# Modulation tiles of a hybrid SSM / attention / expert block moved between stages, and GpSimd's share of the expert weight split removed

### Which function is being tuned?

```python
c_act = jax.nn.silu(c)                                            # one vector of 1024
ada = einsum('bd,lde->lbe', c_act, ada_w) + ada_b                 # 2 layers x 6 x 1024; kv_ada: 2 x 1024 more
for i in range(2):
    sh_m, sc_m, g_m, sh_f, sc_f, g_f = split(ada[i], 6)
    h = modulate(rmsnorm(x, norm_mix_pre[i]), sh_m, sc_m)
    if i == 0:
        y = s5_mixer(h, ...)             # u = h @ w_in; scan; y = gelu(..); z = y @ w_out; z[:, :D] * sigmoid(z[:, D:])
    else:
        k, v = mla_shared_kv(x, c_act, kv_ada_w, kv_ada_b, ...)   # modulated with the kv_ada vectors
        y = mla_attend(h, k, v, ...)                              # 8 heads, causal, 256 positions, then @ w_o
    x = x + g_m * rmsnorm(y, norm_mix_post[i])
    h = modulate(rmsnorm(x, norm_ffn_pre[i]), sh_f, sc_f)
    y = swiglu(h, ...) if i == 0 else moe_swiglu(h, ...)          # d_ff 2816; 8 experts, top 2, 3584 wide
    x = x + g_f * rmsnorm(y, norm_ffn_post[i])
```

### Which lines change?

The third and fourth tile of the output projection are loaded directly behind the first two, and the batches of modulation tiles are cut anew: the third batch is only 24 to 27, the fourth 12 to 17 (behind the FFN), the fifth 18 to 23 (in attention). Tile 24 is multiplied behind the second projection tile, 25 behind the fourth, 26 and 27 behind the gates' product. Behind the FFN the norm is turned ahead of the fourth batch's columns. In attention the scores of two steps ahead stand behind the turning of the current probabilities. GpSimd no longer computes `w_lo` quarters; VectorE does all.

```diff
--- before.py
+++ after.py
@@ -73,11 +73,11 @@
 
 
 
-ADA_BATCHES = [[0, 1, 2, 3], [4, 5, 6, 7, 8, 9, 10, 11], [12, 13, 14, 15, 24, 25, 26, 27], [16, 17, 18, 19],
-               [20, 21, 22, 23]]
+ADA_BATCHES = [[0, 1, 2, 3], [4, 5, 6, 7, 8, 9, 10, 11], [24, 25, 26, 27], [12, 13, 14, 15, 16, 17],
+               [18, 19, 20, 21, 22, 23]]
 ADA_ORDER = [t for batch in ADA_BATCHES for t in batch]
 ADA_AT = [sum(map(len, ADA_BATCHES[:i + 1])) for i in range(len(ADA_BATCHES))]
-ADA_COLS = [0, 1, 3, 4, 5]
+ADA_COLS = [0, 1, 2, 3, 4]
 
 ACT_PAD, DVE_PAD = 20, 25
 MAGIC = 12582912.0
@@ -116,9 +116,7 @@
     tiles = [("ada", t, WCOLS, t) for t in range(4)]
     tiles += [("w_in", i, WCOLS, i) for i in range(2)]
     tiles += [("ada", t, WCOLS, 2 + t % 2) for t in range(4, 12)]
-    tiles += [("w_out", i, WCOLS, i) for i in range(2)]
-    tiles += [("ada", t, WCOLS, 2 + t % 2) for t in range(12, 16)]
-    tiles += [("w_out", i, WCOLS, i) for i in range(2, 4)]
+    tiles += [("w_out", i, WCOLS, i) for i in range(4)]
     mixed = [("ada", t, WCOLS, 4 + i % 3) for i, t in enumerate(range(24, 28))]
     late = [("ffn_" + kind, g, WCOLS // (1 + (kind == "dn" and 2 * g + 2 > F_GROUPS)))
             for kind, g in tile_order(F_GROUPS)]
@@ -683,10 +681,12 @@
             swiglu("f", TB, F_GROUPS, f_hi, f_sg, ffn_tile, Q_FFN, 0)
             squares("ffn0p", psum[:, 4 * BANK:6 * BANK], cols(hsT, 0, D), "quarter_used", Q_EXP,
                     psum[:, 6 * BANK:8 * BANK])
-            squares("mix1", cols(x, 0, D), cols(xn, 0, D), "residual_pool", 2, then=lambda: ada_rows(3, 3))
+            squares("mix1", cols(x, 0, D), cols(xn, 0, D), "residual_pool", 2)
             normed("mix1")
+            ada_rows(3, 3)
             act.wait_ge(S("modulation"), 2)
             modulate("mix1", 24, A_KV, hsT)
+            act.wait_ge(S("modulation"), 3)
             modulate("mix1", 16, 48 + A_SHM, hT)
 
 
@@ -799,27 +799,13 @@
 
             modulation(1, ((8, A_SCF, V_FFNPRE),), ((0, A_GM, V_MIXPOST), (1, A_GF, V_FFNPOST)))
             residual_sum(0)
-            modulation(2, ((16, 48 + A_SCM, V_MIXPRE + 8), (24, A_KV + 8, V_KVNORM)), ())
+            modulation(2, ((24, A_KV + 8, V_KVNORM),), ())
             residual_sum(1)
-            modulation(3, (), ((2, 48 + A_GM, V_MIXPOST + 8),))
+            modulation(3, ((16, 48 + A_SCM, V_MIXPRE + 8),), ((2, 48 + A_GM, V_MIXPOST + 8),))
             modulation(4, ((32, 48 + A_SCF, V_FFNPRE + 8),), ((3, 48 + A_GF, V_FFNPOST + 8),))
             residual_sum(2)
             pool.wait_ge(S("logits"), 2)
             pool.memset(acc[:, :], 0.0).then_inc(S("acc_zeroed"), 1)
-
-            pool.wait_ge(S("items_ready"), 1)
-            n_items = pool.value_load(reg_i[0:1, 0:1], min_val=EXPERTS, max_val=ITEMS)
-
-            with pool.Fori(0, ITEMS) as j:
-                with pool.If(j < n_items):
-
-                    for i in range(2, 4):
-                        qn = Q_EXP + 4 + i
-                        pool.wait_ge(S("w_hi"), qn + 1 + j * E_QUARTERS)
-                        pool.tensor_tensor(w_lo[qn % 4][:, :], tile(N0 + 1, i * QUARTER, QUARTER), w_hi[qn % 4][:, :],
-                                           ALU.subtract).then_inc(S("w_lo_pool"), 1)
-                with pool.Else():
-                    pool.nop()
 
 
         @block.vector
@@ -1172,13 +1158,9 @@
                 if blocks_ == 1:
                     part("gu", 0)
                     gated_result(j)
-                    part("gu", 1, 0, 2)
+                    part("gu", 1)
                     add_result(j)
                     turned_places(j)
-                    dve.wait_ge(S("w_lo_pool"), 2 * (j + 1))
-                    dve.nop().then_inc(S("w_lo"), 2)
-                    dve.wait_ge(S("w_lo"), q0 + 8 + j * E_QUARTERS)
-                    dve.nop().then_inc(S("tile_used"), 1)
                     product(0)
                     item_places(j + 1)
                 else:
@@ -1210,9 +1192,10 @@
             mean_root("ffn0p", D)
             residual("ffn0p", y_, cols(zz, 0, D), hsT)
             normed("mix1")
-            ada_cols(3, 1)
             dve.wait_ge(S("modulation"), 2)
             modulate("mix1", 24, A_KV, hsT)
+            ada_cols(3, 4)
+            dve.wait_ge(S("modulation"), 3)
             modulate("mix1", 16, 48 + A_SHM, hT)
 
 
@@ -1449,9 +1432,11 @@
 
         @block.tensor
         def _(pe):
-            def turned(tag, src):
+            def turned(tag, src, rows=None):
 
                 for k in range(KD):
+                    if rows is not None and k == 6:
+                        pe.wait_ge(S("ada_rows"), rows)
                     for b in range(TB):
                         if k == 0:
                             pe.wait_ge(*((S("normed"), NORMED[tag]) if b == 0 else
@@ -1659,11 +1644,9 @@
             ada(1, 7, 11)
             y(1)
             y(2)
+            y(3)
+            ada_turn(1, 5)
             pe.wait_ge(S("ada_rows"), 2)
-            ada(2, 7, 12)
-            y(3)
-            ada(2, 7, 13)
-            ada_turn(1, 5)
 
             for i in range(4):
                 if i == 1:
@@ -1672,10 +1655,10 @@
                 if i >= 2:
                     pe.wait_ge(S("z_gated"), TB * (i - 1))
                 up_product(Q_OUT + 4 * i, Z_BANKS[i % 2], s_hi, s_lo, T, 0, 0 if i == 0 else None)
-                ada(2, 7, *((14,), (15, 24), (25,), (26,))[i])
+                ada(2, 7, *((), (24,), (), (25,))[i])
             pe.wait_ge(S("z_gated"), 4 * TB)
             gates(1, 4)
-            ada(2, 7, 27)
+            ada(2, 7, 26, 27)
             turned("ffn0", xn)
 
             def swiglu(tag, blocks_, groups, x_hi, x_lo, width, h_, h_hi, h_lo, q0, j):
@@ -1740,14 +1723,15 @@
 
             swiglu("f", TB, F_GROUPS, s_hi, s_lo, T, f_h, f_hi, f_lo, Q_FFN, 0)
             ada(3, 3, *ADA_BATCHES[3])
-            ada_turn(3, 1)
-            pe.wait_ge(S("ada_cols"), ADA_COLS[3])
-            turned("mix1", xn)
+            turned("mix1", xn, rows=4)
+            ada_turn(3, 4)
 
 
             for tag, src, name, done, width, b0 in (("kv", hsT, "dkv", "ckr", KVLORA + ROPE, 6),
                                                     ("mix1", hT, "dq", "cq_", QLORA, 4)):
                 n = AT[name, 0]
+                if tag == "mix1":
+                    pe.wait_ge(S("ada_cols"), ADA_COLS[3])
                 modulated(tag)
                 tile_wait(pe, n)
                 for b in range(TB):
@@ -1863,11 +1847,11 @@
             pe.wait_ge(S("modulation"), 3)
             gates(2, 6)
             for s in range(len(STEPS)):
+                ada(4, 6, *((), (18,), (19,), (20,), (), (22,))[s])
+                turn_probs(s)
                 if s + 2 < len(STEPS):
                     scores(s + 2)
-                if s >= 1:
-                    ada(4, 6, ADA_BATCHES[4][min(s - 1, 3)], ks=range(KD) if s < 4 else range(4 * (s - 4), 4 * (s - 3)))
-                turn_probs(s)
+                ada(4, 6, *((), (), (), (), (21,), (23,))[s])
                 if s == 0:
                     pe.wait_ge(S("gate_row"), 2)
                 attend(s)
```

### What does the profiler show before the change?

The page is one execution under the profiler, slowest core; times in us unless marked ns, Lnnn a source line. Parts: engine busy times, 40 slices in busy tenths (PEclk is TensorE's granted clock), DMA queues, the critical chain, the costliest instruction groups (busy, mean ns, idle before and its releaser), DMA issues.

```text
span 1651.4 us, 24317 instructions
## 1 busy us (share of the span) xinstructions
PE 1551.7 (94%) x8374; PEld 1203.8 (73%) x8374; DVE 1250.0 (76%) x1630; ACT 1014.6 (61%) x1278; POOL 69.4 (4%) x36
## 2 busy tenths in 40 slices
PE   4999679999999879999999999999999999999996
PEld 2766457888665467887887887887887887887885
DVE  7973254555424179989989989989988998998997
ACT  4604354444322148877877877777877886876884
POOL 0000010000000010010001001001001001001000
PEclk9999899999998979999999999999999999999999
DMA  9675874443650818897987997897987987897860
GB/s 400 252 316 196 354 314 190 161 178 137 245 204 1 356 57 349 358 355 304 376 343 303 368 364 298 354 377 287 377 350 286 381 363 304 350 373 300 350 254 25
DMA packets 34018, 475.26 MB, mean 288 GB/s; under 512 B 4016, under 2 KB 4144, under 8 KB 4912
## 3 DMA queue, kind: packets, MB, share of 16 engines
q1 hardware_dynamic: 33968, 474.57, 72.5%
HBM read 473.51 MB, written 1.05 MB: 287 GB/s over the span
## 4 chain that ended last, share of the span: by engine, by line
PE 89%; DVE 4%; issue 2%; ACT 1%; DMA 1%; ACTq 0%; DVEq 0%; SPq 0%
PE psum L1505 24%; PE psum L1507 23%; PE psum L1506 23%; PE psum L1917 2%; PE psum L1471 2%; PE psum L1702 2%; PE psum L1884 2%; PE psum L1560 1%; PE psum L1755 1%; DVE hT L1423 1%; PE psum L1775 1%; PE psum L1939 1%; PE psum L1598 1%; DMA ring<-in_ada 1%; PE psum L1495 1%
## 5 line engine op out<-in xcount | busy, mean ns | idle before, releaser
L1084 DVE TENSOR_TENSOR w_lo<-ring,w_hi 128x1024 fp32r<-128x1024 f32 x738 | 901.0, 1244 | 191.9 <-ACT w_hi L565 167.6
L565 ACT ACTIVATE w_hi<-ring 128x1024 fp32r<-128x1024 f32 x754 | 794.1, 1065 | 276.7 <-PE psum L1507 269.6
L1505 PE MATMUL psum<-w_hi,xe_hi 128*128 128x512 f32 x896 | 359.1, 401 | 12.8 <-DVE w_lo L1084 6.7
L1506 PE MATMUL psum<-w_hi,xe_lo 128*128 128x512 f32 x896 | 355.2, 396 | 0.0
L1507 PE MATMUL psum<-w_lo,xe_hi 128*128 128x512 f32 x896 | 355.0, 396 | 0.0
L1505 PEld LDWEIGHTS psum<-w_hi,xe_hi 128*128 128x128 f32 x896 | 168.9, 188 | 61.3 <-DVE w_lo L1084 13.0
L1507 PEld LDWEIGHTS psum<-w_lo,xe_hi 128*128 128x128 f32 x896 | 168.9, 188 | 40.9
L1506 PEld LDWEIGHTS psum<-w_hi,xe_lo 128*128 128x128 f32 x896 | 169.0, 189 | 39.1
L1505 PE MATMUL psum<-w_hi,e_hi 128*128 128x512 f32 x448 | 185.5, 414 | 0.0
L1507 PE MATMUL psum<-w_lo,e_hi 128*128 128x512 f32 x448 | 177.5, 396 | 0.0
L1506 PE MATMUL psum<-w_hi,e_lo 128*128 128x512 f32 x448 | 176.9, 395 | 0.0
(11 more groups left out here) (332 smaller groups left out, 1430.9 us busy)
## 6 DMA issues: line engine op xcount, KB each, us to landing
ring<-in_e_gu SPq DMA_DIRECT2D x112, 2048.0 KB, 9.4
ring<-in_e_dn SPq DMA_DIRECT2D x56, 2048.0 KB, 7.8
ring<-in_ada SPq DMA_DIRECT2D x28, 2048.0 KB, 11.3
ring<-in_ffn_gu SPq DMA_DIRECT2D x11, 2048.0 KB, 12.4
ring<-in_ffn_dn SPq DMA_DIRECT2D x5, 2048.0 KB, 7.8
ring<-in_w_out SPq DMA_DIRECT2D x4, 2048.0 KB, 9.7
ring<-in_w_in SPq DMA_DIRECT2D x2, 2048.0 KB, 16.3
ring<-in_wo SPq DMA_DIRECT2D x2, 2048.0 KB, 10.8
```

Of the source, the lines that this page charges most:

```text
L565: act.activation(w_hi[qn % 4][:, :], tile(n, i * QUARTER, QUARTER), ACT.Copy).then_inc(S("w_hi"), 1)
L1084: ins = dve.tensor_tensor(w_lo[qn % 4][:, :], tile(n, i * QUARTER, QUARTER), w_hi[qn % 4][:, :], ALU.subtract)
L1505: pe.matmul(dst, hi, w_hi[qn % 4][:, o:o + BANK], start=first, stop=False)
L1506: pe.matmul(dst, lo, w_hi[qn % 4][:, o:o + BANK], start=False, stop=False)
```

### How long did it take before?

| | |
|---|---|
| time, median of 3 runs | 1656.76 us (1656.09 to 1659.97) |
| the profiled execution's own time | 1653.24 us |
| its span | 1651.4 us |
| PE busy | 1551.7 us, 94% of the span |
| PE weight loads (overlap PE) | 1203.8 us, 73% |
| DVE busy | 1250.0 us, 76% |
| ACT busy | 1014.6 us, 61% |
| POOL busy | 69.4 us, 4% |
| DMA | 475.26 MB, mean 288 GB/s |
| granted TensorE clock, mean | 0.975 |

### Did it help?

New time over old: 0.9838, so faster.

The changed kernel takes 1630.38 us (median of 4 runs, 1626.62 to 1633.39) against 1656.95 us before: ratio 0.9838, 95% interval 0.9824 to 0.9852, 26.6 us less. The two profiled executions differ by 24.3 us (span 1627.1 us, its own time 1628.94 us).

The account below looks back on a forecast made before the run. TensorE was taken to set the end in the output projection, except for one load wait. From 1656.8 us, 23.6 us of projection gains, 1 us lost behind the FFN, attention even and 2 us gained in experts gave 1632, between 1626 and 1640.

Parts of the forecast that it names:

- the wait and what stood slow behind it: Output projection: TensorE's 12.13 us wait for a modulation tile, its slow tile (1.8) and slow matmuls (about 1.2) go, 15.1 us.
- Tiles moved into pauses: Modulation tiles 14, 15 and 25 leave the busy stretch for pauses, gaining 3 x 1.85 = 5.5 us.
- The two tiles around the last SSM product let the projection start about 3 us earlier: End of the SSM stage: two modulation tiles around its last product let the output projection start about 3 us earlier.
- The pause behind the FFN: After the FFN: six tiles (11.1 us) replace four against a pause of about 10.5; with the turning, 1 us lost.
- Attention, forecast as about even: Attention: two more tiles cost 3.7 us, scores behind the turning cover 4.2 us of ScalarE waits, a new wait evens it.
- The new wait ahead of the fifth turning: Attention: a probable new wait, given no size, where no tile is left before the fifth turning.
- Experts, forecast 2 us of the 6.1: Experts: the 6.1 us wait for GpSimd's quarters goes, but VectorE's next quarters then hold TensorE; 2 us gained.
- The forecast's rival: Experts: two added VectorE quarters cost 2.4 us in eight items (19 us), clock another 5: 1657 us; within 0.3% 0.03.

### Why was the prediction right in the total, and where it missed?

**The cause of the gain** is the load queue ahead of the third projection tile. Before, TensorE stood 12.1 us for modulation tile 24, then worked through it and half a projection quarter at half clock (granted 0.50 and 0.54). With the new order of loads the projection took 49.05 us instead of 70.1, which is 21.05 of the 24.3 us between the two profiled executions. Tile 24's load was issued in the moment in which TensorE ended tile 15: the loads of the third and fourth projection tile wanted the ring slots of tiles 14 and 15, and all loads behind them waited too. The chain of the kernel before shows tile 15, the issue and the landing:

```profile
169.02 1.90 PE psum L1471 x16
170.94 0.33 SPq L373
171.31 12.13 DMA ring<-in_ada
```

With tile 15 multiplied one product earlier and tile 24 one later in the kernel before, the loads in their order and the work in its stretch, the projection fell from 70.1 to 54.5 us and the kernel from 1655.9 to 1644.2 us. The load landed 7.9 us earlier, which removes most of the wait; the later place of tile 24 covered the rest, an estimated 3.7 us. The forecast had 15.1 us for the wait and what stood slow behind it; it measured 15.6 in the stretch, and 11.6 (medians) to 12.9 (ratio) in the whole, as the clock was lower in two stretches behind.

**Tiles moved into pauses: right.** The forecast took 3 x 1.85 = 5.5 us for three tiles leaving the busy stretch. The changed kernel's projection took 49.05 us against 54.5 with the wait alone removed: 5.45 us. The pause behind took 16.5 us with 11.24 us of TensorE's work in it, 16.2 with 9.26 before, so the tile added there was free to 0.3 us. Both numbers repeat: in four executions with this code the projection took 49.05 to 49.2 us and the pause 16.35 to 16.5.

**"The two tiles around the last SSM product let the projection start about 3 us earlier": this step failed.** The two places did give 1.23 and 1.72 us. But one piece of the second product with the states starts 6.2 to 6.5 us after that product began in all six executions, however fast the pieces ahead of it ran; the profile names no cause for the idle time ahead of it (VectorE's last operation for the states had ended at 121.50 us, TensorE went on at 127.61). In the kernel before, the clock was low ahead of that piece, which cost nothing. With the changed kernel's code it was low behind it: the next product's first piece took 2.35 us instead of 1.29 and the second 1.31 to 1.79 instead of 1.10, in four executions of four. The stretch took 41.55, 42.9, 43.1 and 45.3 us with this code (the last had a slow tile at its start too), against 43.1 and 43.6 without. The profiled execution's 1.55 us is the best of the four, and a gain of 3 us is not shown.

**The pause behind the FFN: wrong side.** The forecast had six tiles in place of four cost 1 us; 1.35 us were gained (13.9 against 15.2). It put the tiles too high (six took 10.5 us, not 11.1, and ended as the norm did) and left out the clock behind them. Before, TensorE stood idle twice there, 1.29 and 1.15 us, and then turned the norm at a granted clock of 0.54, 3.62 us; with six tiles it was busy up to the turning and did it at 1.00 in 2.25 us. These 1.37 us are the gain. It repeats: three further executions with six tiles took 13.9 us, and one more with four took 15.4. That the turning stood behind the modulation's columns cost little: VectorE ended the columns (adaC) at 435.08 us and the norm (xn) at 434.99.

Timeline of the kernel before:

```profile
434.24 0.75 DVE L853 TENSOR_SCALAR xn<-x,stat 128x1024 f32<-128x1024 f32 x1
434.91 0.17 DVE L880 TENSOR_TENSOR adaC<-psum,vec 128x16 f32<-128x16 f32 x1
435.14 3.62 PE L1459 MATMUL psum<-cons,xn 128*128 128x128 f32 x16 [1.15 <-DVE adaC L880]
```

Timeline of the changed kernel:

```profile
403.49 10.51 PE L1456 MATMUL psum<-ring,lanes 128*32 128x512 f32 x96
413.97 2.25 PE L1444 MATMUL psum<-cons,xn 128*128 128x128 f32 x16
```

**Attention, forecast as about even: it lost 2.5 us.** The trade was priced rightly: two tiles more, 3.7 us, against 3.7 of the 4.2 us of waits for ScalarE. The new wait ahead of the fifth turning was named, and measured 1.6 us; what was not priced was the low clock behind it (granted 0.64), on the turning and the tile, 1.6 us: 1.11 instead of 0.60 us and 2.91 instead of 1.85. With one tile moved in front of that turning attention took 44.8 instead of 47.2 us, as long as with four tiles before. With the scores put back ahead of the turning it took 47.8: the new order of the scores alone is worth 0.6 us.

**Experts, forecast 2 us of the 6.1: 3.2 us.** The mechanism was right. VectorE's two quarters beside GpSimd's took 4.54 us, its four alone 4.62, so VectorE reached the next tile's quarters no earlier, and TensorE's wait moved from GpSimd's quarters to those: 6.7 + 6.1 = 12.8 us of waits before, 12.7 after. What was gained, about 0.4 us an item, is not in those waits. It lies in an item's first 14 us (in the second item 13.96 us before and 13.61 after, with nearly the same time behind). Before, ScalarE had to wait for TensorE to free a buffer and left VectorE 0.47 us idle at the quarters after those, and TensorE stopped once more; afterwards VectorE ran on. That this is the whole reason is read from the trace, and no run shows it alone. That the removal is worth about 3 us is shown: putting GpSimd's quarters back cost 3.0 us in the expert stretch of the trace and 2.5 us in the medians, and the expert stretch took 1046.8 to 1047.1 us in three executions with them and 1043.8 to 1044.2 in three without. The forecast's rival, that the two added quarters cost VectorE 2.4 us an item, did not come, since GpSimd had been costing it that already.

**The total came out close in part by luck.** The forecast was 24.8 us of gain; 26.6 were measured, 24.3 between the profiled executions. It had put the start of the projection about 1.5 us or more too high and attention 2.5 us too high, the pause behind the FFN 2.35 us and the experts 1.2 us too low, and these nearly cancel.

Beside GpSimd single quarters of VectorE took 3.4 us, which is one GpSimd subtraction at its shortest (2.4 us) less what had passed of it, and then VectorE's own 1.2; GpSimd's own longest, 3.5 us, is again the two added up. The Trainium skill ("SBUF — State Buffer", section "SBUF: two separate sides") says that the two engines hold a pair of ports in turn, for a whole instruction, where VectorE reads two SBUF inputs and GpSimd's operation reads SBUF, and that the other blocks meanwhile. This trace agrees: 1.2 + 2.2 = 3.4 us, with 3.42 us the longest, and none over 1.23 us once GpSimd did nothing.

### What carries over to other kernels?

Where one queue issues all loads in a fixed order, look for the load that waits for a slot, and ask what stands behind it: the tile that TensorE waited for was not the one whose slot was late. Moving that slot's last use, or the load, was worth the whole wait and the slow clock behind it in the stretch (15.6 us), and less in the kernel (11.6 to 12.9). When an operation in a fixed order is moved to cover one wait, check which chain it covered where it stood, here VectorE's 2.6 us between two turnings. And price an offload to GpSimd by what it does to VectorE: half the quarters took VectorE as long as all of them.

### What did the runs show of the hardware?

- A wait of 12.6 us was followed by one modulation tile at 3.64 us and by matmuls 0.43 us apart instead of 0.23 for about 2.4 us, at a granted clock of 0.50 and 0.54. A wait of only 1.6 us in attention was followed by a turning of 1.11 instead of 0.60 us and a tile of 2.91 instead of 1.85 us, at 0.64 to 0.65; in a second execution of the same code they took 1.08 and 3.06 us. With a wait of 0.9 us in that place they took 0.66 and 1.85.
- The pause behind the projection ran at a granted clock of 0.89 and 0.77 in two executions of the same code for it, with 9.26 and 9.23 us of TensorE's work, and at 0.79 to 0.80 in four of the changed kernel's, with 11.1 to 11.2 us: more work in it did not raise the clock. What set it to 0.89 in one of the six stays open.
- In the SSM stage one piece of TensorE's work never started earlier than 6.2 us after its product began, with up to 2.94 us of idle time ahead of it that the profile puts down to nothing.
- VectorE's subtraction of two SBUF inputs of 128 x 1024 took 1.2 us alone and up to 3.4 us beside GpSimd's; GpSimd's took 2.4 us at its shortest and up to 3.5.
